# Handing over from modulation to the heads: order of first slots, early scaling, shared low halves, later gates

**Profile.** One profiled execution on the slowest core, in us unless ns is written; L12 is line 12 of the kernel. 1 busy time (PEld: TensorE's weight loads), 2 busy tenths in 40 slices (PEclk: granted clock), 3 DMA queues, 4 the chain that ended last, 5 costly groups with the idle time before them and its releaser, 6 DMA issues.

```text
span 1088.2 us, 17346 instructions; the slowest of 8 cores (1073.0 to 1088.2 us)
## 1 busy us (share of the span) xinstructions
PE 969.8 (89%) x6584; PEld 683.1 (63%) x6584; DVE 507.7 (47%) x931; ACT 451.8 (42%) x975; POOL 547.6 (50%) x513
## 2 busy tenths in 40 slices
PE   2586866999999999999999999999999997998877
PEld 0131133768787787878787866886555555777644
DVE  1012245464635455455546484346202118448866
ACT  1231123545455454545454555443312113446654
POOL 2002235675757676757676687567312128542212
PEclk9989868999999999999999999999999998999999
DMA  9899942555656555655556477567764665678996
GB/s 242 257 313 276 315 134 63 141 160 135 167 139 166 134 153 134 163 138 144 154 128 173 124 207 222 162 192 210 205 182 151 179 194 156 158 220 218 291 268 221
DMA packets 137605, 200.99 MB, mean 185 GB/s; under 512 B 11293, under 2 KB 63766, under 8 KB 136884
## 3 DMA queue, kind: packets, MB, share of 16 engines
q1 hardware_dynamic: 129024, 184.59, 59.9%
q10 hardware_dynamic: 8052, 14.66, 4.3%
q0 software_dynamic: 448, 0.65, 0.5%
HBM read 197.20 MB, written 2.66 MB: 184 GB/s over the span
## 4 chain that ended last, share of the span: by engine, by line
PE 64%; DMA 16%; DVE 7%; POOL 6%; issue 4%; ACT 2%; SPq 1%; ACTq 0%; POOLq 0%; DVEq 0%
PE ps L1802 26%; PE ps L1826 16%; DMA wide_raw<-in_ada_w 9%; PE ps L1546 3%; POOL wlo L527 3%; PE ps L1787 3%; PE ps L1488 3%; PE ps L1797 2%; DMA raw<-in_w_in 2%; PE ps L1821 2%; DVE wlo L527 2%; DMA raw<-in_w_out 2%; PE ps L1617 1%; DVE H L527 1%; PE ps L1604 1%
## 5 line engine op out<-in xcount | busy, mean ns | idle before, releaser
L527 POOL TENSOR_TENSOR wlo<-raw,whi 128x512 fp32r<-128x512 f32 x213 | 292.0, 1381 | 261.8 <-ACT whi L520 261.2
L1802 PE MATMUL ps<-whi,H 128*128 128x512 f32 x892 | 326.6, 414 | 20.6 <-POOL wlo L527 9.1
L520 ACT ACTIVATE whi<-raw 128x512 fp32r<-128x512 f32 x340 | 208.9, 632 | 243.9 <-DMA raw<-in_w_in 124.1
L1802 PEld LDWEIGHTS ps<-whi,H 128*128 128x128 f32 x892 | 169.0, 190 | 90.8 <-issue 24.8
L527 DVE TENSOR_TENSOR wlo<-raw,whi 128x512 fp32r<-128x512 f32 x127 | 109.6, 868 | 186.6 <-ACT whi L520 186.1
L1802 PE MATMUL ps<-wlo,H 128*128 128x512 f32 x446 | 176.1, 395 | 0.0
L1826 PE MATMUL ps<-H,whi 128*128 128x512 f32 x352 | 119.6, 422 | 0.0
L1787 PE MATMUL ps<-wide_raw,cz 128*32 128x512 f32 x256 | 72.5, 744 | 46.6 <-DMA wide_raw<-in_ada_w 45.3
L527 POOL TENSOR_TENSOR Ol<-raw,Oh 128x512 fp32r<-128x512 f32 x69 | 93.3, 1361 | 40.8 <-ACT Oh L520 40.6
L1802 PEld LDWEIGHTS ps<-wlo,H 128*128 128x128 f32 x446 | 85.1, 191 | 12.2 <-issue 0.5
L1456 POOL TENSOR_TENSOR H<-xT,H 128x512 fp32r<-128x512 f32 x16 | 23.2, 1468 | 123.4 <-ACT H L819 123.4
(11 more groups left out here) (300 smaller groups left out, 1565.0 us busy)
## 6 DMA issues: line engine op xcount, KB each, us to landing
raw<-in_w_in SPq DMA_DIRECT2D x384, 256.0 KB, 3.4
wide_raw<-in_ada_w SPq DMA_DIRECT2D x64, 512.0 KB, 9.8
raw<-in_ada_w SPq DMA_DIRECT2D x64, 256.0 KB, 3.4
raw<-in_w_out SPq DMA_DIRECT2D x40, 256.0 KB, 7.4
raw<-in_w_proj_a SPq DMA_DIRECT2D x24, 256.0 KB, 4.9
raw<-in_w_proj_b SPq DMA_DIRECT2D x20, 256.0 KB, 4.9
sig<-in_x ACTq DMA_DIRECT2D x4, 1024.0 KB, 11.7
gA<-in_w_out SPq DMA_DIRECT2D x12, 256.0 KB, 7.8
```

What stands on the lines that cost most here:

```text
L520: act.activation(by_block(part(n, 0)), by_block(landing(n)), ACT.Copy).then_inc(s["hi"], 1)
L527: eng.tensor_tensor(by_block(part(n, 1)), by_block(landing(n)), by_block(part(n, 0)).bitcast(F32), ALU.subtract).then_inc(s[sem], 1)
L1802: ins = mm(out, x, part(n, low), start=first and m == 0, stop=final and m == 2)
```

**Timings so far.**

- time, median of 3 runs: 1091.59 us (1087.87 to 1092.18)
- profiled execution: 1089.98 us
- its span, slowest core (core 0): 1088.2 us
- spans of the 8 cores: 1073.0 to 1088.2 us
- TensorE matmul busy: 969.8 us (89%)
- VectorE, ScalarE, GpSimd busy: 507.7, 451.8, 547.6 us
- granted clock of core 0, mean: 0.967

**Reference program.**

```python
mod = silu(c) @ ada_w + ada_b                 # (D) @ (D, 3D) -> shift, scale, gate
h = rms_norm(x, norm_w) * (1 + scale) + shift
z = h @ w_in                                  # q|k|v of A, gate A, beta, decay, q, k, v, gate B, merge gates
(qkv_a, gate_a, b_a, a_a, q_b, k_b, v_b, gate_b, m_a, m_b) = jnp.split(z, _split_points(), axis=-1)
o_a, new_buf, s_new = gdn_branch(qkv_a, gate_a, b_a, a_a, ...)   # conv of 4, delta rule in blocks of 64
q, k, v = rms_norm(q_b), rms_norm(k_b), v_b
o_b = band_attention(q, k, v, ...) * silu(gate_b)
merged = sigmoid(m_a) * (o_a @ w_proj_a) + sigmoid(m_b) * (o_b @ w_proj_b)
y = x + gate * (merged @ w_out)
# inside gdn_branch, both per head and frame:
beta = sigmoid(b_raw)
g = -exp(A_log) * softplus(a_raw + dt_bias)
```

**Change tried.** The first slots of the heads are loaded behind the last modulation tiles instead of ahead of the last two. Six slots are split ahead of the late h tiles instead of four, and two more in the middle of them; `mod_row(3)` goes ahead of these splits. The scaling of x tiles 8 to 15 is done before the shift columns are there, six of them within the modulation loop. Of the low halves of h tiles 8 to 15, VectorE makes the odd ones and GpSimd the even ones. In head 0 the first slot of the second unit comes ahead of the last two slots of the first. Head 0's steps stand 6 places later, the steps of the gates 14 places later.

```diff
--- before.py
+++ after.py
@@ -68,7 +68,10 @@
     slots = []
     fill = [slot for b in range(10) for slot in block("own", b)]
     for h in range(HEADS):
-        slots += mixed([("unit", h, u, c) for u in range(3) for c in range(4)], fill, [2] * 8 + [1] * 4)
+        units = [("unit", h, u, c) for u in range(3) for c in range(4)]
+        if h == 0:
+            units.insert(2, units.pop(4))
+        slots += mixed(units, fill, [2] * 8 + [1] * 4)
     slots += block("own", 10) + block("own", 11)
     fill = block("own", 12) + block("own", 13)
     for c in range(4):
@@ -94,7 +97,8 @@
 ADA_RING = 6
 ADA = [(c, k) for c in range(4) for k in range(KT)]
 ADA_COL = [D, 0, D + WIDE, WIDE]
-EARLY = 4
+EARLY, EARLY_MORE = 6, 8
+HEAD0_LATE, GATES_LATE = 6, 14
 
 
 def ada_tile(k, half):
@@ -249,7 +253,7 @@
 
 SEMAPHORES = """
 ada_used mhalf c_load con_load v_load x_load0 x_load1 wba_load row_load vec_ps cond x_ss x_e x_n xt_ps xt ada_row ada_cps ada_col
-h_full h_hi h_lo wba_hi wba_lo gates zeroed
+h_full h_hi h_lo h_lo_dve wba_hi wba_lo gates zeroed
 hi lo_dve lo_pool used act_link dve_link pool_link
 cin_ready q_part conv_done exp_a act_ready tails nat_ps k_sb vb q_sb sq_k scal_k kn kbg kg
 gbc grow_ps diff et em knT_ps knT mn_ps mn mt_ps st0 lx_ps lx ly_ps ly w_ps w_sb u_ps u_sb
@@ -432,7 +436,7 @@
 
             for h in range(HEADS):
                 for at, step in head_steps:
-                    if PLACE[HEAD0] + GRID * h + at == place:
+                    if PLACE[HEAD0] + GRID * h + at + (HEAD0_LATE if h == 0 else 0) == place:
                         step(h)
             for at, step in steps:
                 if at == place:
@@ -501,12 +505,15 @@
             for m, (c, k) in enumerate(ADA):
                 if m >= ADA_RING:
                     sp.wait_ge(s["ada_used"], m - ADA_RING + 1)
-                if m == len(ADA) - 2:
-                    for n in range(EARLY):
-                        load(n)
                 sp.dma_start(wide_raw[:, m % ADA_RING, :], ada_w[k * P:(k + 1) * P, ADA_COL[c]:ADA_COL[c] + WIDE]).then_inc(ada_landed[m % ADA_RING], 16)
-            for n in range(EARLY, len(SLOTS)):
+            for n in range(len(SLOTS)):
                 load(n)
+
+        def h_ready(eng, k):
+
+            eng.wait_ge(s["h_lo"], k + 1 if k < KT // 2 else KT // 2 + (k - KT // 2) // 2 + 1)
+            if k > KT // 2:
+                eng.wait_ge(s["h_lo_dve"], (k - KT // 2 + 1) // 2)
 
         def turn_of(n):
 
@@ -558,7 +565,7 @@
                         act.copy(cin[:, :], ps[:, ui % 2, 0:Q_COLS]).then_inc(s["q_part"], 1)
                     else:
                         if ui == 0:
-                            act.wait_ge(s["h_lo"], KT)
+                            h_ready(act, KT - 1)
                         act.wait_ge(s["act_ready"], ui)
                         act.copy(cs[:, :, b], ps[:, ui % 2, N - 3:N]).then_inc(s["tails"], 1)
                         act.activation(cacc[:, :], ps[:, ui % 2, :], ACT.Copy, scale=conv_cols[:, b, 3:4]).then_inc(s["cin_ready"], 1)
@@ -851,7 +858,7 @@
             def gate_last():
                 act.wait_ge(s["gates"], GATE_STEP["cum_d"])
                 act.activation(egl[:, :, :], gt[1][:, :, :], ACT.Exp).then_inc(s["gates"], 1)
-            g0 = PLACE[HEAD0]
+            g0 = PLACE[HEAD0] + GATES_LATE
             def tanh_set():
                 act.add_instruction(mybir.InstLoadActFuncSet(name=nc.get_next_instruction_name(), act_func_set_id=EXP_TANH_SET, engine=mybir.EngineType.Activation))
             steps += [(g0 + 9, beta_rows), (g0 + 11, beta_nat), (g0 + 13, gate_exps), (g0 + 15, gate_ln), (g0 + 16, tanh_set), (g0 + 18, gate_sums), (g0 + 20, gate_last)]
@@ -878,15 +885,18 @@
                 if m == 33:
                     act.wait_ge(s["wba_load"], 16)
                     act.activation(wbs[:, :, 0, :], wba[:, :, :], ACT.Copy).then_inc(s["wba_hi"], 1)
+            mod_row(3)
             for n in range(EARLY):
                 split_hi(act, n)
-            mod_row(3)
             for k in range(KT // 2, KT):
                 h_high(k)
+                if k == 11:
+                    for n in range(EARLY, EARLY_MORE):
+                        split_hi(act, n)
 
             for n, slot in enumerate(SLOTS):
                 for ahead in turn_of(n):
-                    if ahead >= EARLY:
+                    if ahead >= EARLY_MORE:
                         split_hi(act, ahead)
                 for place in range(PLACE[n], PLACE[n + 1]):
                     run(place, head_steps, steps)
@@ -1270,18 +1280,23 @@
                 dve.wait_ge(s["ada_cps"], c + 1)
                 dve.tensor_tensor(modT[:, at:at + 8], ps[:, TRN, 0:16].rearrange("p (b g) -> p b g", g=2)[:, :, 0], adab_cols[:, at:at + 8], ALU.add).then_inc(s["ada_col"], 1)
 
-            def h_block(k):
-
+            def h_scale(k):
                 if k % 8 == 0:
                     q = k // 8
                     ks = slice(8 * q, 8 * q + 8)
                     dve.wait_ge(s["xt"], 4 * T)
-                    dve.wait_ge(s["ada_col"], 2 * q + 2)
+                    dve.wait_ge(s["ada_col"], 2 * q + 1)
                     link(dve.tensor_scalar(hA[:, ks], modT[:, KT + 8 * q:KT + 8 * q + 8], 1.0, None, ALU.add))
                     link(dve.tensor_tensor(hA[:, ks], hA[:, ks], norm_col[:, ks], ALU.mult))
+                link(dve.tensor_scalar(xT[:, k, :], xT[:, k, :], hA[:, k:k + 1], None, ALU.mult))
+
+            def h_block(k):
+                if k < 8:
+                    h_scale(k)
+                if k % 8 == 0:
+                    dve.wait_ge(s["ada_col"], 2 * (k // 8) + 2)
                     if k == 0:
                         dve.wait_ge(s["row_load"], 16 * 6)
-                link(dve.tensor_scalar(xT[:, k, :], xT[:, k, :], hA[:, k:k + 1], None, ALU.mult))
                 stt(xT[:, k, :], vmask[:, :], modT[:, k:k + 1], xT[:, k, :], ALU.mult, ALU.add).then_inc(s["h_full"], 1)
 
             for m, (c, k) in enumerate(ADA):
@@ -1293,19 +1308,34 @@
                     mod_col(c - 1)
                 if m in H_PLACES:
                     h_block(H_PLACES[m])
+                if m in H_PLACES and m >= 53:
+                    h_scale(8 + 2 * ((m - 53) // 3))
+                    h_scale(9 + 2 * ((m - 53) // 3))
                 if m == 35:
                     dve.wait_ge(s["wba_hi"], 1)
                     dve.tensor_tensor(wbs[:, :, 1, :], wba[:, :, :], wbs[:, :, 0, :].bitcast(F32), ALU.subtract).then_inc(s["wba_lo"], 1)
+            for k in (14, 15):
+                h_scale(k)
+            mod_row(3)
             for n in range(EARLY):
                 split_lo(dve, n, "lo_dve")
-            mod_row(3)
             mod_col(3)
+
+            def h_low(k):
+                dve.wait_ge(s["h_hi"], k + 1)
+                dve.tensor_tensor(Hl[:, k, :], xT[:, k, :], Hh[:, k, :].bitcast(F32), ALU.subtract).then_inc(s["h_lo_dve"], 1)
             for k in range(KT // 2, KT):
                 h_block(k)
+                if k > 9 and k % 2 == 0:
+                    h_low(k - 1)
+                if k == 12:
+                    for n in range(EARLY, EARLY_MORE):
+                        split_lo(dve, n, "lo_dve")
+            h_low(KT - 1)
 
             for n, slot in enumerate(SLOTS):
                 for ahead in turn_of(n):
-                    if ahead >= EARLY:
+                    if ahead >= EARLY_MORE:
                         split_lo(dve, ahead, "lo_dve")
                 for place in range(PLACE[n], PLACE[n + 1]):
                     run(place, head_steps, steps)
@@ -1457,7 +1487,7 @@
 
             def take_over():
 
-                pool.wait_ge(s["h_lo"], KT)
+                h_ready(pool, KT - 1)
                 for b in (Sb, Vn, AT_):
                     ins = pool.memset(b[:, :, :], 0.0)
                 ins.then_inc(s["zeroed"], 1)
@@ -1465,16 +1495,19 @@
 
             def gates_there():
                 pool.wait_ge(s["gates"], GATE_STEP["gates"])
-            steps += [(PLACE[HEAD0], take_over), (PLACE[HEAD0] + 22, gates_there)]
+            steps += [(PLACE[HEAD0] + 16, take_over), (PLACE[HEAD0] + GATES_LATE + 22, gates_there)]
             for k in range(KT // 2):
                 h_low(k)
             for n in range(EARLY):
                 split_lo(pool, n, "lo_pool")
-            for k in range(KT // 2, KT):
+            for k in range(KT // 2, KT, 2):
                 h_low(k)
+                if k == 10:
+                    for n in range(EARLY, EARLY_MORE):
+                        split_lo(pool, n, "lo_pool")
             for n, slot in enumerate(SLOTS):
                 for ahead in turn_of(n):
-                    if ahead >= EARLY:
+                    if ahead >= EARLY_MORE:
                         split_lo(pool, ahead, "lo_pool")
                 for place in range(PLACE[n], PLACE[n + 1]):
                     run(place, head_steps, steps)
@@ -1728,7 +1761,7 @@
 
             def beta_rows():
                 pe.wait_ge(s["wba_lo"], 1)
```

(10 more changed lines are left out.)

**Effect.** The kernel now needs 0.52% less time.

The changed kernel took 1082.43 us (median of 15 runs) against 1087.81 us for the kernel before on the same chips (15 runs); the ratio is 0.9948, 95% interval 0.9925 to 0.9971, so about 5.7 us less (5.4 us between the medians). One of the changed kernel's runs took 1173.56 us, with a lower granted clock (0.82) on the cores of one die; the ratios and intervals of this document leave such runs out. The profiled execution took 1082.8 us, with spans of 1061.4 to 1081.0 us; core 4 was the slowest.

What follows compares the result with a forecast made beforehand. Matmuls bound the kernel from 230 us on, other engines the handover ahead of it. Terms 4 + 9.8 + 2 = 15.8 us, less 2 us for new short waits, gave 14 us less: 1077.5 us, range 1071 to 1085.

Steps and rivals of the forecast that it cites:

- The load order would give 4 us: Last two modulation tiles: without four weight slots issued ahead, tile 62 lands earlier; 4 us counted of 5.
- TensorE's 9.81 us wait for the last low half of h: Ahead of the beta matmuls: some 27 matmuls fill 6 to 8 us, late rows come 4 us sooner, covering 9.81 us.
- The lower clock costs 2 us less: In the 32 beta matmuls, 9.26 us partly at half the clock after the wait: without that wait, 2 us less.
- The wait for the gate sums stays at 2.71 us: TensorE's wait for the gate sums: expected to stay at 2.71 us, since beta and sums move together.
- New short waits cost 2 us: Where slots from the ninth on are split only after h is whole: 2 us taken off the gain.
- The way to the other side: Head 0's steps, 6 places late, tangle with head 1's; TensorE waits there, ending near 1095 us; chance of slower 0.02.

**Why the prediction held in its total and not in its steps.**

The forecast was 1077.5 us, 14 us less than before, with a range of 1071 to 1085 us; measured were 1082.43 us and 5.7 us less (ratio 0.9948, interval 0.9925 to 0.9971). The time lies in the range; the gain is less than half of the forecast. That the time lies in the range is luck in part: the forecast was counted from 1091.59 us, and 5.7 us less than that is 1085.9 us, just outside, but the kernel before took 1087.81 us in the runs that it was compared with.

**The main cause of the measured gain is the earlier end of the modulation**: the first weight slots no longer stand in the DMA queue ahead of the last two modulation tiles, and the copies of the last modulation row stand ahead of the splits of these slots, which now land later. These two edits alone on the kernel before gave a ratio of 0.9950 (0.9920 to 0.9981), the same as the whole change. (With the old load order put back into the changed kernel the ratio was 0.9967, 0.9931 to 1.0002, so the times alone would allow the rest a share; its trace shows 1 us.) Behind the modulation I measure from "the turn" (the end of TensorE's 16 small matmuls that turn the last modulation row into columns) to "head 3" (ScalarE's first copy out of head 3's k unit, for which it waits on TensorE alone). **The rest of the change would be worth 7 to 8 us (216.2 us from the turn to head 3 before, 208.9 with head 0's steps on time), but this was given back with head 0's steps standing 6 places late**: with the late steps and the reordered slots undone (and the gates 13 places late instead of 14) the kernel took 1077.82 us against 1094.01 us (0.9854, 0.9813 to 0.9896), and with the reordered slots alone undone 0.9945 (0.9914 to 0.9976), as with the whole change.

- *The load order would give 4 us.* Mis-sized, too small. Over the cores the last modulation matmul ended 7.2 us earlier (145.2 to 138.0 us), though executions scatter: in the six traces with the slots behind, the mean was 138.0 to 141.5 us, in the two with them ahead 145.2 and 145.0 us, so 5.4 us between the means. The forecast also overlooked the turn behind it, which fell from 4.2 to 2.9 us: ahead of it TensorE had waited 6.09 us (core 0) for the last two tiles and then worked at the lower clock level (granted clock 0.50 from 144 to 148 us, 3.57 us for the 16 matmuls), now the tiles come without that gap (1.95 us). And it did not price the place of the row copies: with the load order alone the turn took 6.6 us, as ScalarE split four late slots first, and the ratio was 0.9965.

- *TensorE's 9.81 us wait for the last low half of h is covered whole, by later beta matmuls, more split slots and late rows of h that come 4 us sooner.* This is the step that failed. The late rows did not come sooner: the last low half of h was made 18.5 us after the turn before and 18.2 us after it now (mean of 8 cores). The wait for h did vanish, but TensorE's idle time from the turn to head 3 fell only from 16.5 to 14.5 us, where the forecast has it fall by 7.8 us (9.8 less 2 for new waits). Of the 5.8 us that are missing, 4.9 us go with head 0's late steps (last point). TensorE reached the end of its stock of split slots and waited for low halves instead: on core 4 5.2 us within the h work, and 3.3 us in the q unit of head 0. Within the h work VectorE and GpSimd make the low halves of h and those of the slots in the same 16 us, and each slows the other. In the view of the tile xT on core 4 of the changed kernel, 145 to 165 us (minimum, median, maximum in ns), and then, from the timeline, GpSimd's subtraction of the same size while VectorE is idle:

```profile
L1300 DVE SCALAR_TENSOR_TENSOR xT<-vmask,modT,xT x8: 740/1760/1789, 147.8 to 161.3; 128x512 f32<-128x512 f32 x8
...
L1486 POOL TENSOR_TENSOR H<-xT,H x4: 1658/1706/1747, 150.5 to 161.5; 128x512 fp32r<-128x512 f32 x4
L1326 DVE TENSOR_TENSOR H<-xT,H x4: 677/840/1750, 152.7 to 162.7; 128x512 fp32r<-128x512 f32 x4
```

```profile
168.13 1.30 POOL L534 TENSOR_TENSOR Ol<-raw,Oh 128x512 fp32r<-128x512 f32 x1
```

  The shift (L1300) takes 740 ns at the shortest and 1760 ns as the median of the eight; GpSimd's subtraction takes 1.66 to 1.75 us beside VectorE and 1.30 us without it. That agrees with the Trainium skill, page "SBUF — State Buffer", section "SBUF: two separate sides", which says of the port pair that VectorE and GpSimd share that it is an exclusive lock, held for a whole instruction, and that the loser fully blocks. With the low halves of 30 slots cut to an eighth (one run) the stretch to head 1 fell by 10.9 us, 5.6 of it idle time and 5.3 the lower clock, so TensorE does wait for this work; but the waits within the h work fell only from 5.2 to 4.3 us.

- *The lower clock costs 2 us less.* Half right and then lost. The 32 beta matmuls took 7.6 us instead of 9.3, at the full clock (granted clock 1.00 from 169 to 176 us). But new waits at other places brought the lower level back: with core 4 waiting 4.60 us ahead of 188 us, and 1.65 and 1.67 us behind 206 us, the granted clock was 0.52 from 190 to 195 us and 0.53 from 215 to 220 us. From the turn to head 3 the loss by the clock (busy time times one minus the granted clock) went from 7.7 to 9.2 us.

- *The wait for the gate sums stays at 2.71 us.* Missed: it is 4.60 us. The argument was that the beta matmuls and the sums move together, 14 places both. But head 0's convolution moved by 6 only, from place 22 to place 28, and the gates' chain came to stand at places 22 to 36. On VectorE of the changed kernel, core 4:

```profile
179.77 0.19 DVE L1220 TENSOR_TENSOR gt<-gt,bax 128x32 f32<-128x32 f32 x1
181.14 0.69 DVE L534 TENSOR_TENSOR Ol<-raw,Oh 128x512 fp32r<-128x512 f32 x1 [1.18 <-ACT Oh L527]
...
181.98 0.75 DVE L940 SCALAR_TENSOR_TENSOR cacc<-ps,vecT,cacc 128x511 f32<-128x511 f32 x1
...
183.56 0.75 DVE L949 SCALAR_TENSOR_TENSOR cacc<-ps,vecT,cacc 128x509 f32<-128x509 f32 x1
184.22 0.17 DVE L1224 TENSOR_SCALAR gt<-gt 128x32 f32<-128x32 f32 x1
...
187.75 0.19 DVE L1239 TENSOR_TENSOR gg<-gg,vcol 128x32 f32<-128x32 f32 x1
```

  Between two steps of the chain (179.77 and 184.22 us) VectorE makes a slot's low half and three passes of the convolution (181.98 to 184.3 us); the last factor of the gates is there at 187.94 us. With head 0 on time, core 4:

```profile
160.29 0.75 DVE L949 SCALAR_TENSOR_TENSOR cacc<-ps,vecT,cacc 128x509 f32<-128x509 f32 x1
167.19 0.55 DVE L1216 TENSOR_TENSOR bax<-bar 128x64 f32<-128x64 f32 x1 [6.16 <-ACT bar L835]
...
170.04 0.18 DVE L1224 TENSOR_SCALAR gt<-gt 128x32 f32<-128x32 f32 x1 [0.66 <-ACT dtb L841]
...
174.01 0.19 DVE L1239 TENSOR_TENSOR gg<-gg,vcol 128x32 f32<-128x32 f32 x1
```

  the convolution is done at 161 us, while TensorE is still in the beta matmuls, and the chain runs from 167.19 to 174.20 us with a gap of 0.66 us. The wait is 2.40 us.

- *New short waits cost 2 us.* Too small: 5.2 us within the h work, 3.3 us behind 206 us and 1.9 us more for the gate sums are some 10 us, and I had looked for them only behind the ninth slot. The two waits behind 206 us stand behind steps of head 0 as well, on GpSimd and on ScalarE of core 4:

```profile
204.93 1.04 POOL L1369 TENSOR_TENSOR stk<-stk,mhalf 128x4 f32<-128x4 f32 x1
...
206.63 2.95 POOL L534 TENSOR_TENSOR wlo<-raw,whi 128x512 fp32r<-128x512 f32 x2
...
212.11 0.59 ACT L600 COPY knT<-ps 128x512 f32<-128x512 f32 x1 [5.21 <-PE ps L1521]
212.59 0.63 ACT L527 ACTIVATE Oh<-raw 128x512 fp32r<-128x512 f32 x1
...
213.30 1.26 POOL L534 TENSOR_TENSOR Ol<-raw,Oh 128x512 fp32r<-128x512 f32 x1 [1.28 <-ACT Oh L527]
```

  GpSimd makes head 0's scales (L1369) just ahead of the low halves of 206.63 us, for the first of which TensorE waits until 207.95 us. ScalarE stands at head 0's copy of the transposed keys (L600) until 212.11 us, then makes the high half whose low half (213.30 us) TensorE takes at 214.62 us. With head 0 on time the waits at these places are 0.27 us together.

- *The way to the other side: head 0's late steps tangle with head 1's.* Named, priced as a loss of the whole gain, given 2 in 100, and put at nothing in the sum. It happened, mostly inside head 0 (1.2 us of the idle time lie behind head 1's k unit), and cost about 8 us (216.7 against 208.9 us to head 3; 4.9 us of it idle time, 2.6 us the lower clock). That is most of what separates the forecast of 14 us from the 5.7 us measured: without the late steps TensorE's idle time fell by 6.9 us instead of 2.0, near the forecast's 7.8, and the kernel is 16 us faster than before (1077.82 against 1094.01 us).

The kernel with head 0 on time also has the gates 13 instead of 14 places later, since they must stand ahead of head 0's first use of them; what this one place does was not tried alone. It does not decide whether the convolution falls into the chain: on time the convolution stands at place 22, and the chain's first step on VectorE at place 25, or 26 with the gates 14 places late.

What stays open: how much of the 7 to 8 us that the rest would be worth comes from the early scaling, from the shared low halves and from the later gates. None of the three was tried alone.

**What to carry to other kernels.**

When a block of work is moved in a fixed schedule of in-order engines, list what stood between its steps before and what will stand there after: here 6 places of lateness put a convolution into a chain of small steps that TensorE waits for, put other steps ahead of the weight splits, and went with the loss of some 8 us. Ask of the work that is to fill a wait which engines it needs: here the filler's low halves came from the very two engines that were late with h, and 5.2 us of the wait came back in another place. And when a transfer is moved, look at what its consumers then stand in front of: with the load order alone the turn took 6.6 us, with the row copies first 2.8 us (the ratios, 0.9965 and 0.9950, are too close to tell apart).

**What the runs showed of the hardware.**

A wait can cost more than its length, since the burst behind it may run at the lower clock level for some microseconds, and it does not do so each time. In the kernel with head 0 on time both core 0 and core 4 waited 2.4 us for the gate sums (2.41 and 2.40 us). Behind it core 4's granted clock was 0.50 for 5 us (174 to 179 us), core 0's was 1.00 (176 to 181 us). So cores with nearly the same idle time from the turn to head 1 (9.2 us on core 0, 10.1 on core 4) lost 4.3 and 9.3 us to the clock, and took 90.1 and 95.7 us. I had not expected a difference of 5 us from nearly the same waits. The Trainium skill, page "TensorE: Matmul & The Clock Gate", section "HAM oscillation — how this bites in real kernels", tells of a kernel whose matmuls wait for DMA again and again and start at the lower clock after each wait; here the waits were for vector engines, core 4 agrees with it behind the wait for the gate sums, and core 0 does not.
